# Interleaving the next head group's projections with the attention steps of this one, and two sets of temporaries in the state-space layer

## The chip, the cores and the metric

The kernel runs on the 8 cores of one Trainium2 chip. Each core computes one of the 8 batch elements, with the same program and no exchange between cores. The metric is the device time of the slowest core, in microseconds (us). Engines are named as in the profile: PE is TensorE's matmuls, PEld its weight loads, DVE is VectorE, ACT is ScalarE, POOL is GpSimd and SP is SyncE; the last two only issue DMAs around the places that change.

## What is computed

A trunk of four residual layers over x of shape (8, 2048, 1024). Every layer is a token mixer and a SwiGLU feed-forward. The mixers are A (Fourier), B (state space, "S5"), C (dilated attention), A. Two mixers are touched.

```python
# B, after the recurrence: y is (2048, 1024), h the normalised input
y = y_fwd + y_bwd + d_skip * h
g = gelu(y)                                   # tanh form
val, gate = split(g @ w_glu, 2)               # "GLU"
return val * sigmoid(gate)

# C: 3 groups (window, dilation) = (128,1), (512,4), (2048,16), 16 heads of 64 in each
for g, (window, dil) in enumerate(DILATED_GROUPS):
    q = head_rms_norm(qkv[:, :, g, 0], q_gain[g])
    k = head_rms_norm(qkv[:, :, g, 1], k_gain[g])
    v = qkv[:, :, g, 2]
    o, l = dilated_group_attention(q, k, v, bias_g, dil, (window // 2) // dil)   # exp(qk/8 + bias) v
# the three groups are merged by their softmax denominators, then @ w_o
```

## The kernel before, in words

The program is written out by hand as one list of operations. A recording layer gives each operation to an engine's queue in the order of the code, and finds for each the operations that wrote or read its buffers before (by keys such as ("ps", b)); it becomes a semaphore wait on the other engines' counters, and on the engine's own for ACT and DVE. Nothing is reordered: **each engine takes its operations in the order in which the code records them**. Matmul results go to the 8 PSUM banks in turn: `k.nb()` hands out the next bank, whoever asks, and a bank that is handed out again makes the first matmul into it wait for the last reader of what it held.

**Attention (`ph_attn`).** The main loop has 24 iterations: 8 head pairs `hp` times 3 groups `g` with dilation d = 1, 4, 16. One iteration works on two heads and does, one after the other:

1. DMAs: three of `wqkv` (weights of q, k, v for this pair, POOL's queue), four of `hank` (bias rows, SP's queue); four small matmuls and, on DVE, L633 and L635 (and L627) make the bias tiles `EB`.
2. The projections: 3 x 4 of them (w = q, k, v; four blocks of 512 positions). Each is 8 matmuls of 128x512 into one bank. For q and k, ACT squares the bank (L654), one matmul with `bd` sums it per head into a second bank, ACT takes Ln (L657) and Exp (L659) of that into `rstd`, and DVE multiplies bank and `rstd` into `cm` (L663), which for d = 4 and 16 is a write with a stride. For v, ACT copies the bank to `cm` (L652), with a stride too. `sqh` and `rstd` are single buffers, `cm` and `vaug` have two.
3. 17 transposes of v (L293) and three copies into `vaug`.
4. 16 attention steps. A step i has: ACT's Exp of a bank of scores into `Pt[i % 2]` (L709); the scores of step i+2 (one 128x512 matmul of the identity with `EB`, four of q and k with 64 rows); the four matmuls of `vaug` and `Pt` into a bank of outputs, which is used for two steps. After every second step the outputs go to `acc`: by ACT for g = 0 (L734), by DVE's addition for g = 1, 2 (L736).

After the third group of each pair the result is normalised (16 small matmuls, L739 to L759).

**The S5 layer (`ph_s5`, its end).** In `after_rstd`, 4 x 8 blocks of 128x512 go through a chain of seven operations between DVE and ACT: multiply by `rstd` (DVE), add `yTp` (DVE, L1147), square (ACT, L1150), scale and add one (ACT, L1151), multiply (DVE), sigmoid (ACT, L1154), multiply (DVE). The four DVE operations except L1147 are recorded at L793. The temporaries `tmpu`, `tmpv`, `tmpw` are single. Then the GLU: 32 blocks of 16 matmuls, one sigmoid (ACT, L1170) and two DVE operations through `tmpw` and `tmpu`.

Of the kernel before, what the change touches and what calls it, by code (L numbers as in the profile page):

```python
# [159 lines left out]
S = 2048  # L160
# [3 lines left out]
NTB = 4  # L164
# [362 lines left out]
def ph_attn(k, dr, l, j):  # L527
# [69 lines left out]
    it = 0  # L597
    import os
    STOP = float(os.environ.get("ATTN_STOP", "99"))
    for hp in range(8 if STOP > 10 else (1 if STOP > 0 else 0)):  # L600
        for g in range(3):
            d = DILS[g]
            seg = S // d
            bq = it % 2
            it += 1
            for w in range(3):
                c0 = g * 3072 + w * 1024 + hp * 128
                k.dma("pool", wqkv[:, :, w * 128:(w + 1) * 128],
                      wq[:, c0:c0 + 128].rearrange("(kk p) n -> p kk n", p=128), [], [("wqkv", w)])
            if STOP <= 0.2:  # L610
                continue
            for hh in range(2):
                row = (2 * hp + hh) * 3 + g
                for ab in range(2):
                    k.dma("sp", hank[hh * 2 + ab], bass.AP(scr, row * 384 + ab * 128, [[1, 128], [1, 128]]),
                          ["scr"], [("hank", hh * 2 + ab)])
            bt = k.nb()
            for i in range(4):
                k.mm(k.ps[bt][:, i * 128:(i + 1) * 128], hank[i], exch, True, True, [("hank", i), "exch"], [("ps", bt)])
            nvar = (3, 2, 1)[g]  # L620
            if STOP <= 0.4:
                continue
            for hh in range(2):
                src = k.ps[bt][:, hh * 256:(hh + 1) * 256].unsqueeze(1).to_broadcast([128, 2, 256])
                for v in range(nvar):
                    if v == 2:
                        P.op("dve", lambda e, hh=hh, v=v, src=src: e.tensor_copy(EB[hh][v], src),  # L627
                             reads=[("ps", bt)], writes=[("EB", hh, v)])
                        continue
                    mv = 3 if g == 2 else v  # L630
                    mk = ebm[:, mv, :].rearrange("p (a b) -> p a b", a=2)
                    ebt3 = ebtmp.rearrange("p (a b) -> p a b", a=2)
                    P.op("dve", lambda e, src=src, mk=mk, ebt3=ebt3: e.scalar_tensor_tensor(  # L633
                        ebt3, src, 30000.0, mk, ALU.add, ALU.mult), reads=[("ps", bt), "ebm", "ebtmp"], writes=["ebtmp", ("Et", 0), ("Et", 1)])
                    P.op("dve", lambda e, hh=hh, v=v, ebt3=ebt3: e.tensor_scalar(EB[hh][v], ebt3, -30000.0, None, ALU.add),  # L635
                         reads=["ebtmp"], writes=[("EB", hh, v)])
            if STOP <= 0.6:
                continue
            for w in range(3):
                buf = cm[bq][w]  # L640
                for tb in range(NTB):
# [9 lines left out]
                    if w == 2:  # L651
                        P.op("act", lambda e, ov=ov, iv=iv: e.copy(ov, iv), reads=[("ps", b)], writes=[("cm", bq, w)])  # L652
                    else:
                        P.op("act", lambda e, b=b: e.activation(sqh, k.ps[b][:], AF.Square), reads=[("ps", b)], writes=["sqh"])  # L654
                        b2 = k.nb()
                        k.mm(k.ps[b2][:], bd, sqh, True, True, ["bd", "sqh"], [("ps", b2)])
                        P.op("act", lambda e, b2=b2: e.activation(k.rstd[:], k.ps[b2][:], AF.Ln, bias=k.epsb[:], scale=1.0 / 64),  # L657
                             reads=[("ps", b2), "epsb"], writes=["rstd"])
# [4 lines left out]
                        P.op("dve", lambda e, ov=ov, iv=iv, rv=rv, gc=gc: e.scalar_tensor_tensor(  # L663
                            ov, iv, qkg[:, gc:gc + 1], rv, ALU.mult, ALU.mult),
                            reads=[("ps", b), "rstd", "qkg"], writes=[("cm", bq, w)])
            qc, kc_, vc = cm[bq]
            if STOP <= 1:
                continue
            for t0 in (0, 8, 16):
                nt = min(8, 17 - t0)  # L670
                b = k.nb()
                pv = k.ps[b][:].bitcast(BF16)
                for t in range(t0, t0 + nt):
                    k.tr(pv[:, (t - t0) * 128:(t - t0 + 1) * 128], vc[:, t * 128:(t + 1) * 128], k.identb[:],
                         [("cm", bq, 2), "identb"], [("ps", b)])
                k.copy(k.evac_eng(), vaug[bq][:, t0:t0 + nt, :, 0:64],
                       pv[:, 0:nt * 128].rearrange("p (t h e) -> p t h e", t=nt, h=2), [("ps", b)], [("vaug", bq)])
            if STOP <= 2:
                continue
            steps = [(hh, qp) for hh in range(2) for qp in range(8)]  # L680

            def emit_scores(hh, qp):
                hs = slice(64 * hh, 64 * hh + 64)
                bs = k.nb()
# [14 lines left out]
                return bs

            LOOK = 2
            sbank = {}
            for i in range(LOOK):
                sbank[i] = emit_scores(*steps[i])
            bo = None
            for i, (hh, qp) in enumerate(steps):
                pb = i % 2
                bs = sbank.pop(i)
                P.op("act", lambda e, bs=bs, pb=pb: e.activation(Pt[pb], k.ps[bs][:], AF.Exp, scale=0.125),  # L709
                     reads=[("ps", bs)], writes=[("Pt", pb)])  # L710
                if i + LOOK < len(steps):
                    sbank[i + LOOK] = emit_scores(*steps[i + LOOK])
                if qp % 2 == 0:
                    bo = k.nb()
                for qi in range(2):
                    qb = 2 * qp + qi
                    slot = (qp % 2) * 2 + qi
                    for ab in range(2):
                        k.mm(k.ps[bo][0:65, slot * 128:(slot + 1) * 128], vaug[bq][:, qb + ab, hh, :],
                             Pt[pb][:, (qi * 2 + ab) * 128:(qi * 2 + ab + 1) * 128], ab == 0, ab == 1,  # L720
                             [("vaug", bq), ("Pt", pb)], [("ps", bo)])
                if qp % 2 == 1:
                    qq = qp // 2
                    a_ = acc[hh][0:65, :]
                    pin = k.ps[bo][0:65, :]
                    if d == 1:
                        av = a_[:, 512 * qq:512 * (qq + 1)]
                    elif d == 4:
                        av = a_.rearrange("p (m r) -> p m r", r=4)[:, :, qq]
                    else:  # L730
                        av = a_.rearrange("p (m r) -> p r m", r=16)[:, 4 * qq:4 * qq + 4, :]
                        pin = pin.rearrange("p (r m) -> p r m", r=4)
                    if g == 0:
# [48 lines left out]
def ph_s5(k, dr, l, j):  # L782
# [9 lines left out]
    def tt(eng, out, a, b, op, reads, writes):  # L792
        P.op(eng, lambda e: e.tensor_tensor(out, a, b, op), reads, writes)  # L793
# [449 lines left out]
```

How the kernel before makes its waits and increments, by code:

```python
                def f(eng):  # L116
# [13 lines left out]
                        if o.dma and o.dn >= NDMA:  # L130
                            key = ("d", ename, o.dsem)
                            val = o.dval - 16
                            if waits.get(key, 0) < val:
                                waits[key] = val
                        for key, val in waits.items():
                            if seen.get(key, 0) >= val:
                                continue
                            seen[key] = val
                            s = csem[key[1]] if key[0] == "c" else dsem[key[1]][key[2]]
                            eng.wait_ge(s, val)
                        ins = o.fn(eng)
                        if o.dma:
                            ins.then_inc(dsem[ename][o.dsem], 16)
                        elif o.sig:
                            ins.then_inc(csem[ename], 1)
                    n = prog.ndma[ename]
                    for i in range(min(n, NDMA)):
                        cnt = (n - 1 - i) // NDMA + 1
                        if seen.get(("d", ename, i), 0) < 16 * cnt:
                            eng.wait_ge(dsem[ename][i], 16 * cnt)
```

## Time and profile before

| | us |
|---|---|
| median of three timed runs | 6229.42 |
| lowest and highest of the three | 6136.61, 6260.69 |
| the profiled execution, its time | 6121.21 |
| its span on the slowest core (core 1) | 6119.6 |
| spans of all cores | 6098.3 to 6119.6 |

The span is the time from the first to the last instruction of a core; the profiled execution's own time is 1.6 us more. All positions below are microseconds from the start of that span on core 1. The main loop of the attention lies between 2865 and 4743.6, the chain of `after_rstd` between 1959 and 2194, the GLU between 2194 and 2304.

### The profile page before, as it was taken

What the parts mean: (1) busy time and instruction counts of PE and PEld (TensorE: products, weight loads), DVE (VectorE), ACT (ScalarE), POOL (GpSimd) and SP (SyncE); (2) the same over time, 40 slices, a digit from 0 to 9 for tenths busy, and PEclk for the clock granted to TensorE, in tenths of its full rate; (3) what the DMA queues carried; (4) which work ended last, traced back from release to release, by engine and by line L of the source; (5) the groups of instructions that cost most, each with busy time, mean ns of one, the idle gap of its engine ahead of it and who ended that gap; (6) DMA issues with size and microseconds to landing.
All of it is one profiled execution on the core that took longest, in us unless ns stands there. A gap on an engine that the chain in (4) does not pass through costs nothing.

```text
span 6119.6 us, 61759 instructions; the slowest of 8 cores (6098.3 to 6119.6 us)
## 1 busy us (share of the span) xinstructions
PE 4067.7 (66%) x20297; PEld 1953.7 (32%) x20297; DVE 2521.9 (41%) x3770; ACT 1677.8 (27%) x2530; POOL 108.5 (2%) x128
## 2 busy tenths in 40 slices
PE   5889941110050078995776767766776799887998
PEld 3634410110020033442333333333333344363444
DVE  3233366977600443334344334334334333333333
ACT  3021110044400322112544544444444111211111
POOL 0000000000000000000000000000000000000000
PEclk7999975555555589997776776876776899898999
DMA  2142002110141004301111110111110411004111
GB/s 84 42 62 41 12 0 56 25 34 1 25 96 31 0 1 62 52 1 16 14 11 11 14 13 9 16 11 11 14 13 4 76 26 27 28 29 76 27 26 56
DMA packets 261422, 176.70 MB, mean 29 GB/s; under 512 B 165216, under 2 KB 239272, under 8 KB 259064
## 3 DMA queue, kind: packets, MB, share of 16 engines
q0 software_dynamic: 123840, 98.57, 11.7%
q1 hardware_dynamic: 128056, 69.98, 4.5%
q10 hardware_dynamic: 9216, 4.20, 0.2%
q8 instruction: 171, 2.80, 0.2%
q14 instruction: 139, 1.14, 0.1%
HBM read 248.18 MB, written 23.11 MB: 44 GB/s over the span
## 4 chain that ended last, share of the span: by engine, by line
PE 58%; DVE 19%; ACT 10%; issue 6%; DMA 5%; SPq 1%; DVEq 1%; ACTq 0%; POOLq 0%
PE ps L290 57%; DVE arena L793 9%; DVE arena L663 3%; ACT arena L652 2%; DVE arena L385 2%; DMA arena<-s_d 2%; ACT arena L370 2%; ACT arena L654 1%; ACT rstd L657 1%; PE ps L293 1%; SPq L313 1%; DMA arena<-s_vd 1%; ACT rstd L659 1%; DVE rstd L749 1%; ACT arena L709 1%
## 5 line engine op out<-in xcount | busy, mean ns | idle before, releaser
L290 PE MATMUL ps<-arena 128*128 128x512 bf16 (+6 forms) x18278 | 3582.0, 357 | 980.8 <-DMA arena<-s_td 456.8
L290 PEld LDWEIGHTS ps<-arena 128*128 128x128 bf16 (+3 forms) x18278 | 1754.9, 107 | 2891.4 <-issue 1527.6
L431 ACT ACTIVATE arena<-ps 128x512 f32<-128x512 f32 x352 | 210.5, 598 | 1578.3 <-PE ps L290 1575.3
L433 DVE TENSOR_TENSOR arena<-arena,ps 128x512 bf16<-128x512 f32 x352 | 241.8, 688 | 955.4 <-PE ps L290 955.4
L290 PE MATMUL ps<-arena,ones 128*128 128x512 bf16 (+1 forms) x416 | 203.0, 612 | 642.7 <-ACT arena L370 479.3
L793 DVE TENSOR_TENSOR arena<-arena 128x128 f32<-128x128 f32 (+4 forms) x1263 | 531.6, 442 | 197.0 <-ACT arena L1151 54.8
L663 DVE SCALAR_TENSOR_TENSOR arena<-ps,arena,rstd 128x512 bf16<-128x512 f32 x192 | 367.2, 1913 | 336.0 <-ACT rstd L659 179.4
L442 DVE TENSOR_TENSOR xT<-xT,ps 128x512 f32<-128x512 f32 x512 | 352.3, 688 | 263.9 <-PE ps L290 263.8
L385 DVE SCALAR_TENSOR_TENSOR arena<-xT,gsb,rstd 128x512 bf16<-128x512 f32 x256 | 248.1, 969 | 157.2 <-ACT rstd L376 108.8
L290 PEld LDWEIGHTS ps<-arena,ones 128*128 128x128 bf16 (+1 forms) x416 | 52.7, 133 | 786.9 <-issue 786.9
L709 ACT ACTIVATE arena<-ps 128x512 bf16<-128x512 f32 x384 | 222.4, 597 | 216.4 <-PE ps L290 216.3
L1076 ACT CAST arena<-arena 128x64 bf16<-128x64 f32 x512 | 194.9, 541 | 202.9 <-DVE arena L793 202.9
L736 DVE TENSOR_TENSOR arena<-arena,ps 65x512 f32<-65x512 f32 x128 | 135.7, 1060 | 264.2 <-PE ps L290 264.2
L370 ACT ACTIVATE arena<-xT 128x4096 bf16<-128x4096 f32 x36 | 129.8, 3606 | 415.5 <-DVE xT L515 156.5
L290 PE MATMUL ps<-arena,identb 128*128 128x512 bf16 x384 | 221.7, 577 | 0.0
L657 ACT ACTIVATE rstd<-ps,epsb 128x512 f32<-128x512 f32 x192 | 132.3, 689 | 295.5 <-PE ps L290 170.2
L293 PE MATMUL ps<-identb,arena 128*128 128x128 bf16 (+1 forms) x664 | 53.0, 261 | 221.1 <-DVE arena L793 128.9
L654 ACT ACTIVATE arena<-ps 128x512 bf16<-128x512 f32 x192 | 113.5, 591 | 307.6 <-PE ps L290 263.3
L652 ACT CAST arena<-ps 128x512 bf16<-128x512 f32 x96 | 174.4, 1816 | 35.8 <-PE ps L290 30.2
L299 DVE COPY arena<-ps 128x1024 bf16<-128x1024 bf16 (+5 forms) x68 | 39.1, 581 | 291.7 <-PE ps L293 122.1
L299 DVE CAST arena<-ps 128x512 bf16<-128x512 f32 x112 | 72.0, 686 | 210.2 <-PE ps L290 183.2
L293 PE MATMUL ps<-ident,arena 128*128 128x128 f32 (+3 forms) x171 | 37.9, 400 | 160.8 <-DMA arena<-s_log_dt 62.8
(82 smaller groups left out, 1406.6 us busy)
## 6 DMA issues: line engine op xcount, KB each, us to landing
arena<-ffn_w_gate_up POOLq DMA_DIRECT2D x16, 1536.0 KB, 30.8
arena<-ffn_w_gate_up POOLq DMA_DIRECT2D x16, 1280.0 KB, 15.5
arena<-attn_w_qkv POOLq DMA_DIRECT2D x72, 256.0 KB, 4.4
arena<-c_seqtab SPq DMA_DIRECT2D x16, 1032.0 KB, 6.0
arena<-ffn_w_down POOLq DMA_DIRECT2D x8, 1536.0 KB, 43.8
arena<-ffn_w_down POOLq DMA_DIRECT2D x8, 1280.0 KB, 14.9
arena<-x SPq DMA_DIRECT2D x16, 512.0 KB, 3.5
arena<-s_dh SPq DMA_DIRECT2D x16, 512.0 KB, 6.6
```

The lines of the kernel that those rows point to most:

```text
L290: self.P.op("pe", lambda e: e.matmul(out, lhsT, rhs, start=start, stop=stop), reads, writes)
L370: P.op("act", lambda e, ts=ts: e.activation(sq, k.xT[:, :, ts], AF.Square), reads=xk, writes=["sq"])
L385: P.op("dve", lambda e, c=c, o_=o_, x_=x_, r_=r_: e.scalar_tensor_tensor(o_, x_, k.gsb[:, gcol + c:gcol + c + 1], r_, ALU.mult, ALU.mult), ...
L431: P.op("act", lambda e, bg=bg, sb_=sb_: e.activation(sg[sb_], k.ps[bg][:], AF.Silu), reads=[("ps", bg)], writes=[("sg", sb_)])
L433: P.op("dve", lambda e, bu=bu, sb_=sb_, ab=ab, fi=fi: e.tensor_tensor(act[ab][:, fi, :], sg[sb_], k.ps[bu][:], ALU.mult), reads=[("ps", bu ...
L442: P.op(eng, lambda e, bd=bd, dcn=dcn, ts=ts: e.tensor_tensor(k.xT[:, dcn, ts], k.xT[:, dcn, ts], k.ps[bd][:], ALU.add), reads=[("ps", bd), ...
L652: P.op("act", lambda e, ov=ov, iv=iv: e.copy(ov, iv), reads=[("ps", b)], writes=[("cm", bq, w)])
L657: P.op("act", lambda e, b2=b2: e.activation(k.rstd[:], k.ps[b2][:], AF.Ln, bias=k.epsb[:], scale=1.0 / 64), reads=[("ps", b2), "epsb"], wr ...
L663: P.op("dve", lambda e, ov=ov, iv=iv, rv=rv, gc=gc: e.scalar_tensor_tensor(ov, iv, qkg[:, gc:gc + 1], rv, ALU.mult, ALU.mult), reads=[("ps ...
L709: P.op("act", lambda e, bs=bs, pb=pb: e.activation(Pt[pb], k.ps[bs][:], AF.Exp, scale=0.125), reads=[("ps", bs)], writes=[("Pt", pb)])
L793: P.op(eng, lambda e: e.tensor_tensor(out, a, b, op), reads, writes)
L1076: P.op("act", lambda e, d=d, zo=zo, col=col: e.copy(Hist[d][:, :, :, col], Z[zo][:, d, :, :]), reads=[("Z", zo)], writes=[("Hist", d, s_ % ...
```

## The change

The attention's loop body is cut into functions: `pre` (the `wqkv` DMAs), `bias_tiles`, `proj_items` (a list of 12 closures, one for each projection), `vtrans`, `attn` and `normalize`. The first iteration's projections run ahead of the loop as before. In the loop, `attn(it)` takes the 12 projections of iteration it+1 and records one of them in each of its steps 1 to 12, between the scores of step i+2 and the output matmuls of step i; the bias tiles of it+1 are recorded at step 14, and the transposes of it+1 behind step 15. In `normalize` the second broadcast operand moves from `Pt` to the buffer of `sqh`. The number of operations is the same. `ph_s5` gets two sets of `tmpu`, `tmpv`, `tmpw`, and two of the GLU's temporaries.

```diff
+    def proj_items(it):
...
+        for w in range(3):
+            for tb in range(NTB):
+                def item(w=w, tb=tb):
...
+                items.append(item)
+        return items
...
+    def attn(it, nxt_items, nxt_it):
...
+        for i, (hh, qp) in enumerate(steps):
+            pb = i % 2
+            bs = sbank.pop(i)
+            P.op("act", lambda e, bs=bs, pb=pb: e.activation(Pt[pb], k.ps[bs][:], AF.Exp, scale=0.125),
+                 reads=[("ps", bs)], writes=[("Pt", pb)])
+            if i + LOOK < len(steps):
+                sbank[i + LOOK] = emit_scores(*steps[i + LOOK])
+            elif i + LOOK == len(steps) and nxt_it is not None:
+                bias_tiles(nxt_it)
+            if nxt_items and i >= 1:
+                nxt_items.pop(0)()
+            if qp % 2 == 0:
+                bo = k.nb()
...
+    pre(0)
+    bias_tiles(0)
+    for itf in proj_items(0):
+        itf()
+    vtrans(0)
+    for it in range(len(ITS)):
+        hp, g = ITS[it]
+        nxt = it + 1 if it + 1 < len(ITS) else None
+        items = []
+        if nxt is not None:
+            pre(nxt)
+            items = proj_items(nxt)
+        attn(it, items, nxt)
+        while items:
+            items.pop(0)()
+        if nxt is not None:
+            vtrans(nxt)
+        if g == 2:
+            normalize(hp)
...
+    tmps = [[k.A(106496 + (i * 3 + w) * 2048, [128, 512], F32) for w in range(3)] for i in range(2)]
...
+            i_ = kc % 2
+            tu, tv, tw = tmps[i_]
+            ku, kv, kw = ("tmpu", i_), ("tmpv", i_), ("tmpw", i_)
...
+            gi_ = dcn % 2
+            gw = k.A(119424 + gi_ * 4096, [128, 512], F32)
+            gu = k.A(119424 + gi_ * 4096 + 2048, [128, 512], F32)
```

**PE's order, before**, in the attention steps of the first iteration; ps0 to ps7 are the banks, a row with `identb` and the row behind it are the scores of one step, rows of 65x128 the outputs of one step.

```order
L290 MATMUL ps2<-arena,identb 128x512
L290 MATMUL ps2<-arena 128x128 x4
L290 MATMUL ps3<-arena 65x128 [waits c_act]
L290 MATMUL ps3<-arena 65x128 x3
L290 MATMUL ps4<-arena,identb 128x512
L290 MATMUL ps4<-arena 128x128 x4
L290 MATMUL ps3<-arena 65x128 [waits c_act]
L290 MATMUL ps3<-arena 65x128 x3
```

**PE's order with the change**, in the same iteration from the scores recorded at step 3 on; a 128x512 row with "x7" belongs to a projection's 8 matmuls, and the single 128x512 row behind it is the one with `bd`.

```order
L290 MATMUL ps3<-arena,identb 128x512
L290 MATMUL ps3<-arena 128x128 x4
L290 MATMUL ps4<-arena 128x512 [waits c_act]
L290 MATMUL ps4<-arena 128x512 x7
L290 MATMUL ps5<-arena 128x512 [waits c_dve,c_act]
L290 MATMUL ps2<-arena 65x128 x4
L290 MATMUL ps6<-arena,identb 128x512
L290 MATMUL ps6<-arena 128x128 x4
L290 MATMUL ps7<-arena 128x512 [waits c_act]
L290 MATMUL ps7<-arena 128x512 x7
```

Between the scores of one step and those of the next there now stand a projection, which waits for ACT, and the `bd` matmul, which waits for ACT and DVE; the output matmuls behind it have no wait of their own left.

**ACT's order, before**, in the same iteration; L709 is the Exp of a step, L734 the copy to `acc`.

```order
L709 ACTIVATE arena<-ps1 128x512 [waits c_pe]
L734 COPY arena<-ps3 65x512 [waits c_pe]
L709 ACTIVATE arena<-ps2 128x512 [waits c_act]
L709 ACTIVATE arena<-ps4 128x512 [waits c_act]
L734 COPY arena<-ps6 65x512 [waits c_pe,c_act]
```

**ACT's order with the change**, in its steps 3 and 4; L715 is now the Exp of a step, L744 the copy to `acc`.

```order
L715 ACTIVATE arena<-ps4 128x512
L654 ACTIVATE arena<-ps4 128x512 [waits c_pe]
L657 ACTIVATE rstd<-ps5,epsb 128x512 [waits c_act,c_dve,c_pe]
L659 ACTIVATE rstd<-rstd 128x512 [waits c_act]
L744 COPY arena<-ps2 65x512 [waits c_pe]
L715 ACTIVATE arena<-ps7 128x512
L654 ACTIVATE arena<-ps7 128x512 [waits c_pe]
```

Square, Ln and Exp of a projection stand between two Exps of the scores, and each pair of L715 and L654 reads the same bank: first as scores, then as the projection that was put into it.

**DVE's order, before**, in one block of `after_rstd`.

```order
L793 TENSOR_TENSOR arena<-arena 128x512 [waits c_act]
L793 TENSOR_TENSOR arena<-xT,rstd 128x512 [waits c_dve]
L1147 SCALAR_TENSOR_TENSOR arena<-arena 128x512 [waits c_dve,d_act7]
L793 TENSOR_TENSOR arena<-arena 128x512 [waits c_dve,c_act]
L793 TENSOR_TENSOR arena<-arena 128x512 [waits c_act]
```

**DVE's order with the change**, at the same place.

```order
L825 TENSOR_TENSOR arena<-arena 128x512 [waits c_act]
L825 TENSOR_TENSOR arena<-xT,rstd 128x512
L1183 SCALAR_TENSOR_TENSOR arena<-arena 128x512 [waits c_dve,d_act7]
L825 TENSOR_TENSOR arena<-arena 128x512 [waits c_dve,c_act]
L825 TENSOR_TENSOR arena<-arena 128x512 [waits c_act]
```

The order is the same; one wait of DVE on itself, at the first operation of a block, is gone.

## Rows read from the trace of the kernel before

**Rows 1.** The page's slices, 40 of 153 us: granted clock in tenths.

```profile
PEclk7999975555555589997776776876776899898999
```

**Rows 2.** Stretches: length; busy (count) of PE, PEld, DVE, ACT, POOL; clock; DMA; GB/s.

```profile
2865.00:4743.60 1878.60, 1331.77 (x6584) 609.76 (x6584) 759.95 (x788) 872.73 (x1188) 62.87 (x72) 0.73 0.12 12
3345.90:3379.40 33.50, 25.88 (x109) 10.53 (x108) 12.18 (x19) 17.70 (x28) 1.94 (x3) 0.95 0.19 20
3408.30:3449.00 40.70, 26.77 (x96) 10.02 (x96) 22.18 (x12) 23.13 (x28) 2.62 (x3) 0.87 0.16 17
3288.00:3316.90 28.90, 26.57 (x161) 14.90 (x161) 8.18 (x9) 13.09 (x19) 0.00 (x0) 0.50 0.01 1
3316.90:3345.40 28.50, 9.00 (x15) 1.85 (x16) 18.01 (x32) 6.76 (x4) 0.00 (x0) 0.50 0.00 0
2194.00:2304.00 110.00, 101.67 (x454) 45.18 (x455) 43.67 (x64) 22.16 (x32) 5.15 (x6) 0.95 0.06 10
```

**Rows 3.** Timeline, ACT and PE, projections of q and k at d = 1.

```profile
3354.00 0.69 ACT L657 ACTIVATE rstd<-ps,epsb 128x512 f32<-128x512 f32 x1 [0.62 <-PE ps L290]
3354.78 0.63 ACT L659 ACTIVATE rstd<-rstd 128x512 f32<-128x512 f32 x1
3355.72 0.60 ACT L654 ACTIVATE arena<-ps 128x512 bf16<-128x512 f32 x1 [0.31 <-PE ps L290]
...
3353.52 2.10 PE L290 MATMUL ps<-arena 128*128 128x512 bf16 x9 [0.84 <-ACT arena L654]
3356.47 2.10 PE L290 MATMUL ps<-arena 128*128 128x512 bf16 x9 [0.84 <-ACT arena L654]
```

**Rows 4.** Timeline, PE, ACT and DVE, projections at d = 4.

```profile
3424.29 3.86 PE L290 MATMUL ps<-arena 128*128 128x512 bf16 x9 [0.84 <-ACT arena L654]
...
3415.38 2.50 DVE L663 SCALAR_TENSOR_TENSOR arena<-ps,arena,rstd 128x512 bf16<-128x512 f32 x1 [1.76 <-ACT rstd L659]
...
3418.81 0.63 ACT L659 ACTIVATE rstd<-rstd 128x512 f32<-128x512 f32 x1
3419.35 0.58 ACT L654 ACTIVATE arena<-ps 128x512 bf16<-128x512 f32 x1
3419.54 2.49 DVE L663 SCALAR_TENSOR_TENSOR arena<-ps,arena,rstd 128x512 bf16<-128x512 f32 x1 [1.66 <-ACT rstd L659]
...
3420.18 3.27 PE L290 MATMUL ps<-arena 128*128 128x512 bf16 x9 [2.31 <-ACT arena L654]
```

**Rows 5.** Timeline, PE in attention steps, the first at full clock, the others at half.

```profile
3388.47 0.39 PE L290 MATMUL ps<-arena 128*65 128x128 bf16 x4 [0.83 <-ACT arena L709]
...
3466.71 0.63 PE L290 MATMUL ps<-arena,identb 128*128 128x512 bf16 x1
3467.28 1.17 PE L290 MATMUL ps<-arena 64*128 64x128 bf16 x8
3468.24 0.63 PE L290 MATMUL ps<-arena,identb 128*128 128x512 bf16 x1
```

**Rows 6.** Timeline, copies of v on ACT, and the transposes behind them on PE.

```profile
3440.26 10.04 ACT L652 CAST arena<-ps 128x512 bf16<-128x512 f32 x4
...
3450.55 1.97 PE L293 MATMUL ps<-identb,arena 128*128 128x128 bf16 x17 [4.70 <-ACT arena L652]
```

**Rows 7.** Costliest groups in the attention loop: busy us, mean ns, idle before.

```profile
L709 ACT ACTIVATE arena<-ps 128x512 bf16<-128x512 f32 x384 | 222.4, 597 | 216.4 <-PE ps L290 216.3
L736 DVE TENSOR_TENSOR arena<-arena,ps 65x512 f32<-65x512 f32 x128 | 135.7, 1060 | 264.2 <-PE ps L290 264.2
```

**Rows 8.** Timeline, DVE in `after_rstd`, one block.

```profile
1975.98 0.69 DVE L793 TENSOR_TENSOR arena<-arena 128x512 bf16<-128x512 f32 x1 [2.10 <-ACT arena L1154]
1976.78 0.69 DVE L793 TENSOR_TENSOR arena<-xT,rstd 128x512 f32<-128x512 f32 x1
1977.65 1.09 DVE L1147 SCALAR_TENSOR_TENSOR arena<-arena 128x512 f32<-128x512 f32 x1 [0.18 <-DVE arena L793]
...
1982.76 0.69 DVE L793 TENSOR_TENSOR arena<-xT,rstd 128x512 f32<-128x512 f32 x1
```

More of the change, by code:

```diff
@@ L596, in ph_attn @@
     wq = dr["attn_w_qkv"][j]
[L597 to L641, printed above, removed]
@@ L642, in ph_attn @@
+    def proj_items(it):
+        hp, g = ITS[it]
+        d = DILS[g]
+        bq = it % 2
+        items = []
+        for w in range(3):
+            for tb in range(NTB):
+                def item(w=w, tb=tb):
+                    buf = cm[bq][w]
                     ts = slice(tb * TB, (tb + 1) * TB)
@@ L662, in ph_attn @@
                         gc = w * 3 + g
[L663 to L684, printed above, removed]
+                        P.op("dve", lambda e: e.scalar_tensor_tensor(ov, iv, qkg[:, gc:gc + 1], rv, ALU.mult, ALU.mult),
+                             reads=[("ps", b), "rstd", "qkg"], writes=[("cm", bq, w)])
+                items.append(item)
+        return items
@@ new lines, in vtrans @@
+    def vtrans(it):
+        bq = it % 2
+        vc = cm[bq][2]
+        for t0 in (0, 8, 16):
+            nt = min(8, 17 - t0)
+            b = k.nb()
+            pv = k.ps[b][:].bitcast(BF16)
+            for t in range(t0, t0 + nt):
+                k.tr(pv[:, (t - t0) * 128:(t - t0 + 1) * 128], vc[:, t * 128:(t + 1) * 128], k.identb[:],
+                     [("cm", bq, 2), "identb"], [("ps", b)])
+            k.copy(k.evac_eng(), vaug[bq][:, t0:t0 + nt, :, 0:64],
+                   pv[:, 0:nt * 128].rearrange("p (t h e) -> p t h e", t=nt, h=2), [("ps", b)], [("vaug", bq)])
@@ new lines, in attn, with emit_scores @@
+    def attn(it, nxt_items, nxt_it):
+        hp, g = ITS[it]
+        d = DILS[g]
+        bq = it % 2
+        qc, kc_, vc = cm[bq]
+        steps = [(hh, qp) for hh in range(2) for qp in range(8)]
+        def emit_scores(hh, qp):
+            hs = slice(64 * hh, 64 * hh + 64)
+            bs = k.nb()
+            if g == 0:
+                var = 0 if qp == 0 else (1 if qp == 7 else 2)
+            elif g == 1:
+                var = 0 if qp % 2 == 0 else 1
+            else:
+                var = 0
+            ebv = EB[hh][var].rearrange("p a b -> p (a b)")
+            k.mm(k.ps[bs][:], k.identb[:], ebv, True, False, ["identb", ("EB", hh, var)], [("ps", bs)])
+            for qi in range(2):
+                qb = 2 * qp + qi
+                for ab in range(2):
+                    k.mm(k.ps[bs][:, (qi * 2 + ab) * 128:(qi * 2 + ab + 1) * 128],
+                         kc_[hs, 128 * (qb + ab):128 * (qb + ab + 1)], qc[hs, PAD + 128 * qb:PAD + 128 * (qb + 1)],
+                         False, (qi == 1 and ab == 1), [("cm", bq, 0), ("cm", bq, 1)], [("ps", bs)])
+            return bs
+        LOOK = 2
+        sbank = {}
+        for i in range(LOOK):
+            sbank[i] = emit_scores(*steps[i])
+        bo = None
+        for i, (hh, qp) in enumerate(steps):
[11 more added lines that the diff above has]
+                bo = k.nb()
+            for qi in range(2):
+                qb = 2 * qp + qi
+                slot = (qp % 2) * 2 + qi
+                for ab in range(2):
+                    k.mm(k.ps[bo][0:65, slot * 128:(slot + 1) * 128], vaug[bq][:, qb + ab, hh, :],
+                         Pt[pb][:, (qi * 2 + ab) * 128:(qi * 2 + ab + 1) * 128], ab == 0, ab == 1,
+                         [("vaug", bq), ("Pt", pb)], [("ps", bo)])
+            if qp % 2 == 1:
+                qq = qp // 2
+                a_ = acc[hh][0:65, :]
+                pin = k.ps[bo][0:65, :]
+                if d == 1:
+                    av = a_[:, 512 * qq:512 * (qq + 1)]
+                elif d == 4:
+                    av = a_.rearrange("p (m r) -> p m r", r=4)[:, :, qq]
+                else:
+                    av = a_.rearrange("p (m r) -> p r m", r=16)[:, 4 * qq:4 * qq + 4, :]
+                    pin = pin.rearrange("p (r m) -> p r m", r=4)
@@ L699, in emit_scores @@
[L699 to L733, printed above, removed]
-                        P.op("act", lambda e, av=av, pin=pin: e.copy(av, pin), reads=[("ps", bo)], writes=[("acc", hh)])
-                    else:
-                        P.op("dve", lambda e, av=av, pin=pin: e.tensor_tensor(av, av, pin, ALU.add),
-                             reads=[("ps", bo), ("acc", hh)], writes=[("acc", hh)])
@@ L738, in ph_attn, with normalize @@
-        for hh in range(2 if STOP > 3 else 0):
+                    P.op("act", lambda e, av=av, pin=pin: e.copy(av, pin), reads=[("ps", bo)], writes=[("acc", hh)])
+                else:
+                    P.op("dve", lambda e, av=av, pin=pin: e.tensor_tensor(av, av, pin, ALU.add),
+                         reads=[("ps", bo), ("acc", hh)], writes=[("acc", hh)])
+    def normalize(hp):
+        for hh in range(2):
             P.op("act", lambda e, hh=hh: e.activation(acc[hh][64:65, :], acc[hh][64:65, :], AF.Ln),
@@ new lines, in after_rstd @@
+            P.op("act", lambda e, tu=tu, tv=tv: e.activation(tv, tu, AF.Square), reads=[ku, kv], writes=[kv])
+            P.op("act", lambda e, tv=tv: e.activation(tv, tv, AF.Identity, bias=oneb, scale=0.044715), reads=[kv, "oneb"],
+                 writes=[kv])
+            tt("dve", tv, tv, tu, ALU.mult, [kv, ku], [kv])
+            P.op("act", lambda e, tv=tv, tw=tw: e.activation(tw, tv, AF.Sigmoid, scale=1.5957691216057308), reads=[kv, kw],
+                 writes=[kw])
+            tt("dve", gT[:, kc, ts], tu, tw, ALU.mult, [ku, kw], [("gT", tb)])
```

91 lines of the change are left out of this document (52 added, 39 removed).

## The prediction

> **What bounds the kernel now.** I read the clock's slices first [rows 1]: the attention takes slices 19 to 31 and its clock is granted at 0.6 to 0.7, against 0.8 to 0.9 in the dense layers around it. Then the sums over its stretches [rows 2]. The main loop takes 1878.6 us, with PE busy 1332, ACT 873, DVE 760: no engine is full, PE is nearest, and its clock is 0.73. So I went through one head pair stretch by stretch. In the projections of q and k, PE works 2.10 us for a `bd` matmul and 8 projection matmuls, then waits 0.84 us for ACT's Square (d = 1, [rows 3]); at d = 4 and 16 one takes 4.16 us, the distance of two L663 [rows 4], since DVE needs 2.5 us for its strided write and `rstd` is single. There the clock is 0.95 and 0.87 [rows 2], that is mostly the 2.4 GHz level. In the attention steps PE is full but its clock is 0.50, the 1.2 GHz level [rows 2], and a step takes 1.53 us [rows 5]. Between them the transposes wait 4.7 us for the copies of v, which queue up on ACT at 2.5 us each [rows 6]. So the loop is bound by chains: in the projections through PE, ACT and DVE, in the steps by PE at its low level. The change wants to fill the first with the second. The question is whether a step with a projection in it takes less than one of each: 2.94 + 1.53 = 4.5 us at d = 1, 4.16 + 1.53 = 5.7 at d = 4 and 16, 5.3 on average.
>
> **The change, q and k steps.** The 23 iterations with a successor have 8 steps each that carry a projection of q or k, 184 in all. On PE the order is scores of step i+2, projection, `bd` matmul, outputs of step i. On ACT it is Exp of step i, Square, Ln, Exp. Two things tie them to each other. First, ACT takes these in turn, so Exp of step i+1 starts only when the projection's Exp is issued. Second, a step takes 3.5 banks on average (scores, projection, its sum, half a bank of outputs), so from step 3 on the projection gets the bank in which the scores of this very step lay, and must wait until ACT's Exp has read them: the pairs of L715 and L654 on one bank in ACT's order show it, and so does c_act at the first matmul of each projection. So nothing of the projection is done early, and a step is one round: Exp of the scores 0.60 [rows 7], to PE 0.15 (L654 ends at 3356.32, PE starts at 3356.47), 8 matmuls 1.88 (9 take 2.10), to ACT 0.10, Square 0.60, to PE 0.15, `bd` matmul to Ln 0.48, Ln to Exp 0.78 [rows 3], Exp to the next instruction of ACT 0.54 [rows 4]. The sum is **5.3 us** with the projection at 2.4 GHz. At 1.2 GHz 9 matmuls take 3.86 [rows 4], so 8 take 3.4, and with 0.2 for the `bd` matmul the round is **7.0 us**. The scores and outputs lie beside it: 0.39 us for the outputs and some 0.6 for the scores (half of the low level's) at 2.4 GHz, 0.6 + 1.2 at 1.2 GHz [rows 5], against the 1.9 us from `bd` to the end of the next Exp. DVE is no bound: 2.5 for L663 and half of 1.06 for L736 [rows 4, 7]. What was waited for in the projections (4.16 us) is hidden, and the round takes its place.
>
> Which level? The rows have no such mixture, so both ends stand, 5.3 and 7.0. I take three bursts in four at the low level, **6.6 us**. The nearest rows are those where a burst comes after a pause: after 2.31 us of waiting 9 matmuls took 3.27, and the next 3.86, though the stretch around them was at the high level [rows 4]; with the change each burst comes 3.4 us after the end of the last, and between them PE has only the `bd` matmul and a step's scores and outputs, which alone were run at 0.50 even where PE was full [rows 2]. For the high level speak the projections at d = 4, half of whose time is waiting and whose clock is 0.87 [rows 2]. The Trainium skill (TensorE: Matmul & The Clock Gate, "Why this matters for your kernels") says that long idle gaps between bursts bring the clock down, and shorter ones don't; PE's idle gaps in a step are 0.8 and 1.4 us by the sum above, so by the rule all 184 steps would take 5.3 us and the loop would come to 1839 us (the second rival). The trace disagrees with it in the attention steps, where PE has no gap at all and the clock is 0.50.
>
> **The other steps.** Steps 9 to 12 carry a copy of v. In the first, the projection still waits for the Exp: 0.60 + 0.15 + 1.88 or 3.4 + 0.1 + 2.5 is 5.2 to 6.8, I take 6.0; then ACT alone is the bound with 0.5 + 2.5 = 3.0, or PE if its clock is low; I take 3.2. That is 15.6 for an iteration whose successor has d = 4 or 16 (16 of them, 250 us). At d = 1 the copy takes 0.6, and PE is the bound at about 2.8: 4.1 + 3 x 2.8 = 12.5 (7 of them, 88 us). Steps 13 to 15 and 0, the bias matmuls, the transposes (2.0, [rows 6]) and the first scores: 3 x 1.53 + 0.4 + 2.0 + 3.5 = 10.5, 23 times, 241 us; the queueing of v's copies before the transposes goes. In 8 iterations ACT has the copy to `acc`, L744, in every second of 8 steps: 32 x 0.5 = 16 us. In step 2 the projection doesn't yet wait for an Exp, which gives back 1 us in each of 23: -23 us. The normalisation stays at 29 us [rows 2] for each of 8 pairs, 232 us; its chain through DVE and PE already goes one block at a time, so the single second operand costs nothing. The first projections and the last attention have no partner: 33.5 + 1.5 + 25 = 60 us. DMAs: POOL's and SP's queues have only these loads, `wqkv` is asked for as soon as the last matmul on it is done, as before, and the first waits are behind step 1: nothing.
>
> Loop: 184 x 6.6 + 250 + 88 + 241 + 16 - 23 + 232 + 60 = 1214 + 864 = **2078 us**, against 1878.6: +200 us. With 5.3 it is 975 + 864 = 1839 (-40), with 7.0 it is 1288 + 864 = 2152 (+273).
>
> **The S5 edits.** The order of DVE and ACT in `after_rstd` stays, and each engine takes its queue in order: the multiply of block kc+1 still stands behind the last multiply of block kc, which waits for the sigmoid. So two sets of temporaries overlap nothing. Only DVE's wait on itself at the start of a block goes. A block takes 5.98 us, and the first multiply follows the last at 0.80 [rows 8]; without the wait it can follow at its own 0.69 or a little less: 0.1 to 0.2 us in 32 blocks, -3 to -6, I take -5. In the GLU PE is busy 102 of 110 us at clock 0.95 [rows 2] and the temporaries hold up nobody: 0. If the edits overlapped as they are meant to, DVE would be the bound with 3 x 0.69 + 1.09 = 3.2 us a block [rows 8], and 32 x 2.8 = 90 us would go; the order excludes it.
>
> The sum is +200 - 5 = +195 on 6121.2: **6316 us** for an execution like the profiled one. The timed runs shown lie 0.3 to 2.3% above the profiled one and their median 1.8%; I put my forecast 0.5% above my sum, at **6350**.
>
> **Rivals.**
> - *The steps overlap freely (faster).* If the bank and ACT's order didn't tie the round, a step would be bound by L663's chain, 4.2 us at d = 4 and 16 (128 steps), and by PE's 2.1 + 1.2 = 3.3 us at d = 1 (56): 722 + 864 = 1586, or -293, and with S5 -298: 5823. The Trainium skill (Perfetto Trace Analysis, "Optimization Strategy") says that where the most-contended engine changes between regimes, interleaving them may help, which speaks for this. Against it stands the order on one bank. It begins to win wherever a step falls under 5.3 us on average. Chance 0.08.
> - *The clock stays high (no change).* 5.3 us a step: -40 - 5, 6076. Chance 0.2; with a part of the bursts low, anything up to my forecast.
> - *The clock stays low (slower still).* 7.0 us a step: +273 - 5, 6389, and with the v steps at PE's low level, 4.8 instead of 3.2 in 69 of them, 110 more: 6500. Chance 0.1.
> - *The change does nothing* that a measurement sees, since what the pairing gains the rounds lose, about 5.7 us a step: +34 - 5, 6150. Chance 0.06.
>
> **The numbers.** My forecast has 0.56. A measurement of this kernel can tell about 2% from no change, which is 122 us, and it is passed at 6.2 us a step. Slower by over 2%: my forecast but for a tenth of it, the low clock, and a third of the high-clock case's upper part: 0.66. Within 2%: 0.26. Faster: 0.08. The range leaves out the free overlap and part of the high-clock case below, and part of the low-clock case above: from 6130 (5.6 us a step) to 6520 (7.0 us and the timed runs' 1.8%).
>
> **What would show it.** In the profile of the changed kernel PE's first projection matmul of a step waits for ACT L715, not for a weight or DVE; L715 to L715 is 5.3 to 7.0 us in steps 3 to 8, and I expect a burst of 8 at 3.4 us more often than at 1.9. The transposes wait for v no more. The attention loop's clock stays near 0.75. `after_rstd` still takes 5.8 us or more a block. I am wrong if a step takes under 5 us, so that the wait for L715 isn't the one that ends last; if the clock in the steps is 0.9 or more; or if the parts outside of the 184 steps, where I rounded most, are 50 us shorter.

## The result

| | before | with the change |
|---|---|---|
| median of the timed runs (10 each) | 6254.15 us | 6497.89 us |
| lowest | 6122.12 us | 6324.88 us |
| span of the profiled execution | 6119.6 us | 6323.0 us |
| attention loop, first `wqkv` DMA to the DMA of `attn_w_o` | 1878.7 us | 2078.8 us |

The change makes the kernel slower: the ratio of comparable runs is **1.0334, 95% interval 1.0292 to 1.0376**. In many runs of either kernel the four cores of one die, sometimes of both, had a lower granted clock and the run took 1 to 7% longer, which is what the medians hold; the ratio leaves those runs out, and below the lowest run of a kernel, or a core that kept its clock, stands for it.

The profile after, the page's slices (the attention is in slices 19 to 32; [rows 1] is the same row of the kernel before):

```profile
PEclk7999965555555599997776767767777799988999
```

The sums over the attention's main loop and over two rounds in it; the columns are those of [rows 2], core 4:

```profile
2868.60:4946.50 2077.90, 1350.34 (x6464) 573.00 (x6584) 748.60 (x788) 847.37 (x1188) 63.05 (x72) 0.73 0.11 11
3285.00:3288.40 3.40, 3.38 (x8) 1.01 (x8) 2.90 (x2) 0.00 (x0) 0.00 (x0) 0.52 0.00 0
3288.40:3292.00 3.60, 1.25 (x11) 0.63 (x10) 0.40 (x1) 2.40 (x4) 0.00 (x0) 0.96 0.00 0
3292.00:3295.40 3.40, 3.34 (x8) 1.02 (x8) 2.10 (x1) 0.00 (x0) 0.00 (x0) 0.55 0.00 0
```

The loop is 200 us longer, and PE, DVE and ACT are busy for nearly as long in it as before (1350, 749 and 847 us busy against 1332, 760 and 873 in [rows 2]). Its mean clock is the same 0.73. But look at two rounds (a round is the time from one Exp of the scores, L715, to the next): the 8 matmuls of a projection run at 0.52 and 0.55, and the 3.6 us between two such bursts, with a `bd` matmul and a step's scores and outputs, have 0.96. **The clock is high when there is little to do and low when there is much.** It is so in most rounds: in steps 3 to 8 on core 4, 121 of the 137 bursts that the trace holds took 2.9 to 3.6 us, at a clock under 0.6, and the other 16 took 1.9 us.

The timeline of the same rounds shows the chain, first ACT, then PE ("x5" is the `bd` matmul and the four of the outputs):

```profile
3284.30 0.58 ACT L715 ACTIVATE arena<-ps 128x512 bf16<-128x512 f32 x1
3288.59 0.60 ACT L654 ACTIVATE arena<-ps 128x512 bf16<-128x512 f32 x1 [3.71 <-PE ps L290]
3290.02 0.69 ACT L657 ACTIVATE rstd<-ps,epsb 128x512 f32<-128x512 f32 x1 [0.83 <-PE ps L290]
3290.80 0.63 ACT L659 ACTIVATE rstd<-rstd 128x512 f32<-128x512 f32 x1
3291.34 0.58 ACT L715 ACTIVATE arena<-ps 128x512 bf16<-128x512 f32 x1
...
3285.02 3.47 PE L290 MATMUL ps<-arena 128*128 128x512 bf16 x8 [1.47 <-ACT arena L715]
3289.44 0.61 PE L290 MATMUL ps<-arena 128*128 128x512 bf16 x5 [0.94 <-ACT arena L654]
3289.89 0.38 PE L290 MATMUL ps<-arena,identb 128*128 128x512 bf16 x1
3290.20 0.39 PE L290 MATMUL ps<-arena 64*128 64x128 bf16 x4
3292.06 3.37 PE L290 MATMUL ps<-arena 128*128 128x512 bf16 x8 [1.48 <-ACT arena L715]
```

L715 ends at 3284.88, the projection's burst starts 0.14 us later (PE stood for 1.47 us), takes 3.47 us instead of 1.88, L654 follows, then `bd`, L657, L659, and the next L715 starts 7.04 us after the last. Who waited for whom in the loop, in total us and times:

```profile
DVE arena L663 <- ACT rstd L659: 684.2, 157, 10.5
ACT arena L654 <- PE ps L290: 599.7, 191, 5.6
PE ps L290 <- ACT arena L715: 298.3, 238, 2.3
PE ps L290 <- ACT arena L654: 166.8, 186, 1.4
```

The same wait in the loop of the kernel before, where L709 is the Exp of the scores:

```profile
PE ps L290 <- ACT arena L709: 51.6, 80, 1.4
```

PE's wait for L715 is new as a wait of projections. ACT's Square waits 600 us for PE, against 263 before: it waits for a burst that starts only behind L715, and for a burst at the low level. In experiment 5, with the same wait for the Exp and the bursts at the high level, the Square still waits 447.5 us, so about 150 of the 337 us more are the level and the rest is the tie.

### The profile page after: what moved, and what is told of

Its sections match the earlier page's. It is cut to its first block, busy times and chain, and to the rows that moved or that the text cites. A ratio compares the mean times of both kernels' runs of the same rounds, so it can differ in the third digit from the quotient of the medians.

```text
span 6323.0 us, 60712 instructions; the slowest of 8 cores (6289.5 to 6323.0 us)
## 1 busy us (share of the span) xinstructions
PE 4070.7 (64%) x19975; PEld 1914.4 (30%) x20297; DVE 2507.3 (40%) x3770; ACT 1650.9 (26%) x2530; POOL 108.7 (2%) x128
## 4 chain that ended last, share of the span: by engine, by line
PE 57%; DVE 17%; ACT 13%; issue 7%; DMA 5%; SPq 1%; DVEq 1%; ACTq 0%; POOLq 0%
PE ps L290 56%; DVE arena L825 9%; ACT rstd L657 2%; DVE arena L385 2%; ACT arena L715 2%; ACT arena L654 2%; DMA arena<-s_d 2%; ACT arena L370 2%; ACT rstd L659 2%; SPq L313 1%; DMA arena<-s_vd 1%; ACT arena L652 1%; DVE arena L299 1%; PE ps L293 1%; DVE rstd L761 1%
## 5 line engine op out<-in xcount | busy, mean ns | idle before, releaser
L290 PE MATMUL ps<-arena 128*128 128x512 bf16 (+5 forms) x17988 | 3640.4, 358 | 1205.4 <-DMA arena<-s_td 460.9
L290 PEld LDWEIGHTS ps<-arena 128*128 128x128 bf16 (+3 forms) x18278 | 1724.0, 105 | 3166.9 <-issue 1875.2
L663 DVE SCALAR_TENSOR_TENSOR arena<-ps,arena,rstd 128x512 bf16<-128x512 f32 x192 | 367.2, 1912 | 882.6 <-ACT rstd L659 684.2
L715 ACT ACTIVATE arena<-ps 128x512 bf16<-128x512 f32 x384 | 238.5, 632 | 179.5 <-PE ps L290 178.5
L654 ACT ACTIVATE arena<-ps 128x512 bf16<-128x512 f32 x192 | 114.7, 597 | 644.1 <-PE ps L290 599.7
L657 ACT ACTIVATE rstd<-ps,epsb 128x512 f32<-128x512 f32 x192 | 132.0, 687 | 147.0 <-PE ps L290 135.0
L290 PE MATMUL ps<-arena,identb 128*128 128x512 bf16 x358 | 157.8, 441 | 8.9 <-DVE arena L746 8.9
L297 ACT COPY arena<-ps 128x1024 bf16<-128x1024 bf16 (+3 forms) x64 | 47.3, 741 | 377.5 <-PE ps L293 256.0
```

The source lines that it names most:

```text
L290: self.P.op("pe", lambda e: e.matmul(out, lhsT, rhs, start=start, stop=stop), reads, writes)
L654: P.op("act", lambda e: e.activation(sqh, k.ps[b][:], AF.Square), reads=[("ps", b)], writes=["sqh"])
L657: P.op("act", lambda e: e.activation(k.rstd[:], k.ps[b2][:], AF.Ln, bias=k.epsb[:], scale=1.0 / 64), reads=[("ps", b2), "epsb"], writes=[" ...
L663: P.op("dve", lambda e: e.scalar_tensor_tensor(ov, iv, qkg[:, gc:gc + 1], rv, ALU.mult, ALU.mult), reads=[("ps", b), "rstd", "qkg"], write ...
```

## The experiments

The kernel before was timed again on each chip that was used; its lowest runs there are 6119.4 to 6124.6 us, so lowest runs from different chips can be set side by side. "The step" is the distance of two score Exps on ACT, as mean over the 184 steps that carry a projection of q or k; in the changed kernel it is 6.59 us. Where one core's trace is read, it is the slowest core's unless another is named.

**1. The S5 edits alone** (`ph_attn` as before, `ph_s5` as in the change).

> The kernel before with the S5 edits alone (two sets of GELU and GLU temporaries). My theory, that the engines' order is unchanged and only one wait of DVE on itself goes: 5 us less than before, a ratio of 0.999, a GELU block at 5.8 to 5.9 us instead of 5.98. The rival, that the two sets overlap blocks: up to 90 us less, a ratio of 0.985, a block at 3.2 to 4.5 us. A second rival, that the S5 edits carry a part of the 200 us that were lost: a ratio over 1.005.

Measured: ratio 0.9985, interval 0.9934 to 1.0036, span 6106.6 us. DVE's timeline in `after_rstd` of this run:

```profile
2004.33 0.69 DVE L793 TENSOR_TENSOR arena<-arena 128x512 bf16<-128x512 f32 x1 [0.82 <-ACT arena L1158]
2004.94 0.68 DVE L793 TENSOR_TENSOR arena<-xT,rstd 128x512 f32<-128x512 f32 x1
2005.80 1.09 DVE L1151 SCALAR_TENSOR_TENSOR arena<-arena 128x512 f32<-128x512 f32 x1 [0.17 <-DVE arena L793]
2008.52 0.69 DVE L793 TENSOR_TENSOR arena<-arena 128x512 f32<-128x512 f32 x1 [1.64 <-ACT arena L1155]
2010.04 0.69 DVE L793 TENSOR_TENSOR arena<-arena 128x512 bf16<-128x512 f32 x1 [0.82 <-ACT arena L1158]
```

The block's first multiply follows the last of the block before at 0.61 us instead of 0.80 [rows 8], and DVE still waits for ACT twice in each block: 5.71 us instead of 5.97. From the first block's L1151 (L1147 before) to the last block's it is 209 us instead of 217, some 8 us. That is too little for the timed runs to tell. Nothing overlaps.

**2. The attention edits alone** (`ph_s5` as before).

> The kernel before with the attention edits alone. If the two edits add: the changed kernel's 6323 plus what the S5 edits gave back, 9 us, 6332, a ratio of 1.034 to 1.036. Under 1.025 the S5 edits would have cost something by what they meet elsewhere.

Measured: lowest run 6317.89, spans of the cores 6286 to 6315, loop 2071.6 us; the lowest run of the kernel before on this chip is 6124.62, a ratio of 1.032. The whole loss is here. The 8 or 9 us of the S5 edits, which I expected to be missing (6332), are within what the cores of one run differ by; the run doesn't show them.

**3. Banks of their own.** Scores, outputs, projections and sums each take turns in their own set; the order on every engine stays.

```diff
+    POOLS = {"sc": [0, 1, 2], "out": [3, 4], "pr": [5, 6], "sum": [7]}
...
-            bs = k.nb()        # scores
+            bs = pool("sc")
...
-                bo = k.nb()    # outputs
+                bo = pool("out")
...
-                    b = k.nb()     # projection (also bias tiles and transposes)
+                    b = pool("pr")
...
-                        b2 = k.nb()    # its sum
+                        b2 = pool("sum")
```

> The changed kernel with PSUM banks of their own for scores (3), outputs (2), projections (2) and their sums (1); the order on every engine is as in the changed kernel, so ACT still takes a step's Exp behind the projection's Exp. If the bank tie makes the round: a projection needn't wait for the Exp of its step, PE's way from bd to bd is 0.22 + 0.33 + 0.6 + 1.88 + 0.85 = 3.9 us at the high level, L663's chain sets 4.2 at d = 4 and 16, the clock rises, L715 to L715 is 4.2 to 4.5 us, the loop some 1660 us and the kernel near 5900. If ACT's order alone makes it: no change, 6.6 us a step, 6323. If the mixture keeps the clock low whatever the waits: 6.4 us a step, 6290.

Measured: ratio 0.9679, interval 0.9651 to 0.9707; span 5922.4 us; loop 1678.4 us at a clock of 0.83; step 4.62 us. ACT and PE in its steps (L722 is the Exp of the scores, L661 the Square; group d = 16 running, its successor at d = 1):

```profile
3261.97 0.58 ACT L722 ACTIVATE arena<-ps 128x512 bf16<-128x512 f32 x1
3263.15 0.60 ACT L661 ACTIVATE arena<-ps 128x512 bf16<-128x512 f32 x1 [0.60 <-PE ps L290]
3264.47 0.69 ACT L664 ACTIVATE rstd<-ps,epsb 128x512 f32<-128x512 f32 x1 [0.73 <-PE ps L290]
3265.25 0.63 ACT L666 ACTIVATE rstd<-rstd 128x512 f32<-128x512 f32 x1
3265.79 0.58 ACT L722 ACTIVATE arena<-ps 128x512 bf16<-128x512 f32 x1
...
3260.07 0.61 PE L290 MATMUL ps<-arena 128*128 128x512 bf16 x5 [0.84 <-ACT arena L661]
3260.51 0.38 PE L290 MATMUL ps<-arena,identb 128*128 128x512 bf16 x1
3260.82 2.23 PE L290 MATMUL ps<-arena 64*128 64x128 bf16 x12
3263.89 0.61 PE L290 MATMUL ps<-arena 128*128 128x512 bf16 x5 [0.84 <-ACT arena L661]
```

The order on ACT is that of the changed kernel, and yet in these rounds PE waits for nothing but the Square (over the whole loop it waits 57.5 us for the Exp of the scores, against 298.3): scores and projection follow each other (the x12 are four scores and the 8 of the next projection), all at the high level. 3.82 us a step here, and 4.2 where DVE's strided write comes after (L663, here L670). The mean is higher because of step 1, which takes 7.8 to 8.9 us. So of the two ties the **bank** is the one that counts; that ACT's order alone makes the round, the rival, is refuted.

**4. The Exp ahead.** Banks in turn as in the change, but the Exp of step i+1 is recorded ahead of the projection of step i (the removed call is shortened; `emit_exp` holds it now).

```diff
-            bs = sbank.pop(i)
-            P.op("act", ... AF.Exp of bs into Pt[i % 2] ...)
+            if i + 1 < len(steps):
+                emit_exp(i + 1)
```

> The changed kernel with the Exp of step i+1 recorded ahead of the projection of step i, so that it stands before that projection's Square on ACT and has read its bank before the projection of step i+1 asks for it; banks in turn as in the changed kernel. By my theory both ties are gone: 4.0 to 4.4 us a step with the clock high, the kernel near 5900, as with separate banks. If separate banks help and this doesn't, or the other way round, one of the two ties was the one that counted. If the mixture keeps the clock low: 6.4 us a step, 6290.

Measured: ratio 0.9594, interval 0.9566 to 0.9622; lowest run 5871.39; loop 1633.0 and step 4.24 us on core 6. The same matmuls in the same banks: the bank's reader is simply earlier. This edit changes ACT's order and with it releases the bank, so by itself it can't tell the two ties apart; it agrees with experiment 3 and sets no bank aside.

**5. More work for PE in the pause.** The changed kernel, with four useless matmuls ahead of the scores recorded in steps 1 to 8; the real one overwrites what they leave.

```diff
+            for _ in range(fill):        # 4 in steps 1 to 8, else 0
+                k.mm(k.ps[bs][:], k.identb[:], ebv, True, True, ...)
             k.mm(k.ps[bs][:], k.identb[:], ebv, True, False, ...)
```

> The changed kernel with four more 128x512 matmuls (the identity with the bias tile, overwritten by the real one) before the scores that are recorded in steps 1 to 8: more work for PE in the pause between two bursts, the result unchanged. If the pause with light work is what brings the clock down for the next burst: the rounds go to 5.3 to 5.6 us, the clock of the loop rises to 0.85 or more, and the kernel gets faster by up to 200 us against the changed one, 6120 to 6200, though PE does 736 matmuls more. If the clock has nothing to do with the pause: 4 x 0.43 = 1.7 us more in a pause of 1.3, so 0.4 us more a step, 6400.

Measured: lowest run 6132.3 us, span 6130.6, loop 1894.4, step 5.67: with 736 matmuls more than the changed kernel it is **192 us faster**. The sums over its loop:

```profile
2866.00:4759.00 1893.00, 1298.04 (x7319) 579.89 (x7319) 747.84 (x787) 847.43 (x1188) 62.98 (x72) 0.87 0.12 12
```

The timeline of two rounds, ACT and then PE (L718 is the Exp of the scores, L655 the Square):

```profile
3303.81 0.58 ACT L718 ACTIVATE arena<-ps 128x512 bf16<-128x512 f32 x1
3309.05 0.58 ACT L718 ACTIVATE arena<-ps 128x512 bf16<-128x512 f32 x1
...
3304.53 1.89 PE L290 MATMUL ps<-arena 128*128 128x512 bf16 x8 [0.50 <-ACT arena L718]
3307.25 0.61 PE L290 MATMUL ps<-arena 128*128 128x512 bf16 x5 [0.84 <-ACT arena L655]
3307.70 1.24 PE L290 MATMUL ps<-arena,identb 128*128 128x512 bf16 x5
3308.87 0.39 PE L290 MATMUL ps<-arena 64*128 64x128 bf16 x4
3309.77 1.89 PE L290 MATMUL ps<-arena 128*128 128x512 bf16 x8 [0.50 <-ACT arena L718]
```

The tie stays (PE waits for L718), but the burst takes 1.89 us instead of 3.4, and the round is 5.24 us, the sum for the high level. PE's busy time in the loop is even lower than without the extra work, 1298 against 1350 us. So the loss has two factors, and this separates them: tied rounds at the high level cost almost nothing against before (loop +16 us), and the low level in the bursts costs the rest. More work between the bursts was enough to bring the level up; it isn't necessary, since in experiments 3 and 4 the level rose (0.83 in the loop) without any, when the ties went and the bursts came closer.

**6. Another order in `after_rstd`**, on the changed kernel, with its two sets (the removed loop is told in words).

```diff
-            for each kc: multiply, add, square, scale, multiply, sigmoid, multiply
+        first(0)                      # multiply, add, square, scale
+        for kc in range(KC):
+            if kc:
+                third(kc - 1)         # last multiply
+            second(kc)                # middle multiply, sigmoid
+            if kc + 1 < KC:
+                first(kc + 1)
+        third(KC - 1)
```

> The changed kernel with the operations of after_rstd recorded in another order, with the same two sets of temporaries: last multiply of block kc-1, middle multiply and sigmoid of block kc, first four operations of block kc+1. If it is the order in the queues that kept the two sets from overlapping: a block at 4.1 us instead of 5.9, 55 to 60 us less than the changed kernel, 6265. If ACT or DVE can't go faster for another reason: no change, 6323.

Measured: lowest run 6265.86 us, 59 less than the changed kernel's, as expected. The block: 4.1 to 4.6 us, mostly 4.2 (core 4; its last block here takes 4.27).

```profile
2004.41 0.69 DVE L825 TENSOR_TENSOR arena<-arena 128x512 f32<-128x512 f32 x1 [1.46 <-ACT arena L1188]
2005.02 0.68 DVE L825 TENSOR_TENSOR arena<-xT,rstd 128x512 f32<-128x512 f32 x1
2005.88 1.10 DVE L1184 SCALAR_TENSOR_TENSOR arena<-arena 128x512 f32<-128x512 f32 x1 [0.17 <-DVE arena L825]
2006.88 0.69 DVE L825 TENSOR_TENSOR arena<-arena 128x512 bf16<-128x512 f32 x1
2008.68 0.69 DVE L825 TENSOR_TENSOR arena<-arena 128x512 f32<-128x512 f32 x1 [1.11 <-ACT arena L1188]
```

One wait for ACT in a block instead of two: the sigmoid has come back by the time that DVE needs it.

**7. Both orders.** Experiments 4 and 6 together.

> The Exp of step i+1 ahead of the projection of step i, and the new order in after_rstd. The two gains lie in different layers and should add: 5871 - 58 = 5813, a ratio of 0.950 to the kernel before. If not, one of them changes what the other meets (the clock or a DMA at the border of the layers), and the ratio stays at 0.96.

Measured: lowest run 5827.28 us against 6119.65 of the kernel before on this chip, 0.952; span 5825.6. The gains add, to within 14 us of what I expected.

**8. PE works while ACT squares.** As 7, with the step's order projection, scores, outputs, `bd`, and a second buffer for `rstd`.

> As the last, and in each step the projection comes first, then the scores, the outputs and only then the matmul with bd, so that PE works while ACT squares; rstd gets a second buffer (the bias tiles' temporary), so that L663 holds up the next Ln no more. If a step is now bound by PE's wait for the Square at d = 1 and by L663 through rstd at d = 4 and 16, it falls from 4.24 to 3.2 to 3.4 us, 150 to 190 us less: 5640 and a clock of the attention loop over 0.9. If ACT's queue is what bounds it (0.6 x 2 + 0.69 + 0.63 = 2.6 us busy a step, with gaps 3 or more), 3.6 us and 5700. If neither, 5813.

Measured: lowest run 5742.43 us against the same 6119.65, 0.938; loop 1544.4; step 3.78. That is 85 us less than 7, half of what I expected, and the clock of the loop is 0.83, not over 0.9. Where the running group is d = 1 or 16, the step takes 3.3 to 3.4 us, as expected; where it is d = 4, half of the steps take some 6 us. PE's waits in the loop name one cause:

```profile
PE ps L290 <- DVE arena L760: 106.4, 60, 2.8
```

L760 is DVE's addition of the outputs to `acc`; it is queued behind L667 (2.5 us), and the next projection has been given its bank. This is a second bank tie. It isn't new: in kernel 7, where the addition is L752, the same wait already takes half as much, and at d = 4 the step was 4.6 us there against 3.7 at d = 16.

```profile
PE ps L290 <- DVE arena L752: 51.4, 46, 1.7
```

**9. The same with banks of their own** (the edit of experiment 3 on kernel 8).

> The last kernel with banks of their own as in the first bank experiment. There, where the running group adds its outputs on DVE (g = 1, 2), a projection or score matmul waited for DVE's addition, 106 us in all, since banks in turn give it the bank of the outputs. If that is a bank tie again: no such wait, the steps of 6 us at g = 1 go, the mean step falls from 3.8 to 3.3 to 3.5 us, 60 to 100 us less, 5660. If DVE's own work (2.5 + 0.6 us a step) is the bound: 3.8 stays, 5740.

Measured: lowest run 5775.41 us, above kernel 8's 5742.43. In that run cores 0 to 3, at a granted clock of 0.82, have spans of 5672 to 5685 us, against 5711 to 5739 on the same cores in experiment 8, and cores 4 to 7, at 0.80 to 0.81, have 5748 to 5774; on core 1 the loop takes 1490.9 us and the step 3.51. By the medians of cores 0 to 3 it is 56 us less, a little under what I expected. PE's wait for the addition is gone from its list of waits, and where the running group is d = 4 the step is 3.7 us instead of 4.6; where it is d = 1 it has grown from 3.4 to 3.8. So the gain is shown on four cores only; by whole runs kernel 8 is the fastest.

## Why the prediction was right or wrong

The direction, the cause and the size in the profile were right; **the forecast for the timed runs was too small**. The sum was +195 us on the profiled execution, 3.2%; the spans of the profiled executions differ by 203.4 us, 3.3%, and the ratio of the runs is 1.0334. But then I set the timed runs 0.5% above my sum (6350), while the shown median of before stood 1.8% above its own profile. Against that median 6350 is only 1.9% more, against the later 6254.15 only 1.5%. The step that failed is that one: "I put my forecast 0.5% above my sum". The runs showed that both medians stand above their profiled executions by nearly the same, 2.2 and 2.7%, so the ratio of the sum, 1.032, should have been carried over to the shown median: 6428. The measured median, 6497.89, is another 70 us above that, mostly because both medians stood further above their profiles than the 1.8% that was shown. For its range the prediction did use the 1.8%, and for its forecast it didn't.

Step by step:

- *The round of q and k steps.* 5.3 us at the high level, measured 5.24 to 5.35 (in the change where a burst ran high, and in experiment 5); 7.0 at the low level, measured 6.7 to 7.1, and 7.4 to 7.7 where ACT's copy to `acc` stands in the round. Taken 6.6, measured 6.59. Both ties were in the sum; only the bank was needed (experiment 3). The prediction gives 1.9 us from `bd` to the end of the next Exp; by the terms of its own sum it is 2.4 (0.48 + 0.78 + 0.54 + 0.60), and nothing hangs on it.
- *The level.* I took three bursts in four as low, from what came after a pause of 2.3 us [rows 4]. As a mean over the 184 steps that came out, but not as I thought of it: it isn't an even mixture. In steps 4 to 8 nearly all bursts are low and the round is 7.0 us; step 3 takes 6.0 and step 2 only 4.0, step 1 takes 7.5. So 6.59 is luck in part. Experiment 5 shows that more work between the bursts is enough to bring them up. The Trainium skill (TensorE: Matmul & The Clock Gate, "Why this matters for your kernels") warns of long idle gaps between bursts of matmuls. I read it as saying that shorter gaps do no harm, and that reading did not hold here: PE's gaps in the rounds shown were 0.94 and 1.48 us, and the bursts around them had 0.52 to 0.55.
- *The other steps.* Copies of v: 15.6 and 12.5 us expected, 14.8 to 15.8 and 12.7 measured. Everything but the 184 steps: 2078.8 - 184 x 6.59 = 866 us, by the sum 887 (the 864 with the 23 us that were taken off for step 2, which the mean of 6.59 contains). The transposes wait for v no more, as expected: 0.8 us in the whole loop, against 92.3.
- *The loop.* 2078 expected, 2078.8 measured. That it is so close is luck in part: with the 23 us for step 2 taken off, 6.48 us a step were expected, so the steps are 21 us longer in all, and the rest is 21 us shorter.
- *The S5 edits.* -5 expected, some -8 by the length of the chain: without the wait on itself DVE starts 0.61 us after the last start, less than its own 0.69. So a block takes 5.71 us, a little less than the 5.8 that I named as the least. No overlap, as the order said; experiment 6 shows that the order was all that was missing.
- *The free overlap*, the rival on the other side, was right about what lies behind the tie: 4.2 us where DVE's strided write bounds (measured 4.1 to 4.3 in experiment 3), 3.3 us at d = 1 (3.8, since PE still waits 0.84 us for the Square, which I had left out, and its own work takes 3.0).

The interleaving isn't bad in itself. With the bank tie cut, by banks of their own or by an earlier reader, it brings 3 to 4%, and with PE's wait for the Square filled, 6%, of which 1% is the new order in `after_rstd`.

## What to carry to other kernels

When two loops are woven into one, count what they now share: here one turn of 8 banks served four kinds of tiles, and a tile of one loop was given the bank that the other loop's slowest reader still held. Give each kind its own banks, or record the reader earlier; and remember that a second set of buffers brought next to nothing here (8 us), on engines that take their queues in order, until the order of the code let the second block start (59 us more). Before filling PE's pauses with light work, look at the clock in the rows of the heavy work behind them: a mixture can turn the clock against the work.

## What the runs showed of the hardware that I had not expected

- The clock can fall into step with the loop. In steps 3 to 8 of the changed kernel 121 of 137 bursts of 8 full matmuls ran at under 0.6 of the clock (0.52 and 0.55 in the rounds shown) and the 3.6 us of light work between them mostly at over 0.9 (0.96 in those shown); PE never waited for L715 longer than 2.3 us, and mostly under 1.5. The rounds were then mostly 6.7 to 7.4 us long, over several steps in a row.
- 736 more matmuls of 128x512 made the kernel 192 us faster (6132.3 against 6324.9), the clock of the loop 0.87 instead of 0.73, and PE's busy time 52 us less.
- On DVE, an instruction that doesn't wait for the one before starts 0.61 us after it, though each takes 0.69; one that waits starts at 0.80.
